# A decoder step on one core: blocks of ada_w in pairs behind every second gemm block

## The chip, the cores and the metric

One core of one Trainium2 chip. The metric is the device time of one launch in microseconds (us). The names are the profile's: PE is TensorE, PEld its weight loads, DVE VectorE, ACT ScalarE, POOL GpSimd, SP SyncE, the engine that issues the weight loads. Lines such as L488 are of the kernel before.

## The reference

One inference step of a decoder with two layers, for a prompt of 256 tokens and 8 samples of 8 tokens, 320 tokens in all, in float32, with a width of 2048. Layer 0 mixes tokens by retention with 8 heads, layer 1 by pooling over windows. The core of it:

```python
cs = jax.nn.silu(c)
for i in range(DEPTH):
    mod = cs @ ada_w[i] + ada_b[i]
    sh1, sc1, g1, sh2, sc2, g2 = jnp.split(mod, N_ADA, axis=-1)
    h = rmsnorm(x, norm_mix_g[i]) * (1.0 + sc1[:, None]) + sh1[:, None]
    ...
    x = x + g1[:, None] * out
    h = rmsnorm(x, norm_ffn_g[i]) * (1.0 + sc2[:, None]) + sh2[:, None]
    x = x + g2[:, None] * swiglu(h, ffn_w_in[i], ffn_w_out[i])
```

`c` has 9 rows (the prompt and 8 samples), and `ada_w` is 2048 x 12288 for each layer, 384 blocks of 512 KB where all other weights together have 792.

## The kernel before, in words

All weights stream from HBM once, in blocks of 512 x 256 float32 (512 KB), into a ring of four slots, `raw`. There are two kinds of block.

A **gemm block** is a piece of a weight that all 320 tokens need. ACT copies it to a rounded high half (`split`, L488), DVE subtracts to get the low half (`split`, L731), and PE multiplies high by high, low by high and high by low: 24 matmuls of 320 columns (`gemm`, L1168 to L1170). The halves have four slots of their own (`SPLIT_SLOTS`), so ACT and DVE may be up to four blocks ahead of PE. A raw slot of a gemm block is free when DVE has made the low half.

An **ada block** is a piece of `ada_w`. PE multiplies it as it is with the 9 rows of silu(c), four matmuls side by side on a quarter of the array each (`ada_block`, L1183; the profile has eight records of them a block). Its raw slot is free when PE has done so. Four ada blocks make a strip's sum: ACT copies it out (`copy_ada`, L497), PE folds the four quarters together and turns them (`fold_ada`, L1197), DVE adds the bias (`take_mod`).

A lap is eight gemm blocks, and its half, four gemm blocks, is a strip. 64 ada blocks run by themselves at the start (16 strips of four), and 320 are spread over the laps: behind each gemm block of two laps of every head's three, and of both w_in laps of every step of the first FFN (11 steps of 512 hidden columns) and of the first step of the second FFN. The laps with w_out, the laps for the retention gates and the rest of the second FFN have none.

Each engine runs a program of its own, written out by hand. SP issues loads in order; before each it waits for the block that held the slot four loads earlier (L279). `load_block` (L287) issues a gemm block and then the ada block that is owed to the gemm block before, so an ada block's load stands one gemm block late: g0 g1 a0 g2 a1 g3 a2. `pass_block` (L116) keeps the other engines' count of the ring, `unit`, in step with that.

ACT's `lap` (L508) splits block k of the lap and, after the split of k == 6, copies the sum of the lap's first strip; the sum of the second strip is copied after the split of k == 2 of the next lap (`pend`). PE's `lap16` (L1201) does a gemm block, then, in the first block of a strip (k == 0), the fold of the strip before, and then the ada block. In the heads the folds stand a lap later (`beside`).

```python
                    if (k == 2 and pend) or (k == 6 and ada):
                        copy_ada()
```

POOL loads and stores the retention states, 1 MB at a time, four each way in every head. A norm stands ahead of every mixer, FFN and the end; before it, ACT and DVE split the first blocks of the lap that follows (`split_ahead`, L518).

Of the kernel before, what the change touches and what calls it, by code (L numbers as in the profile page):

```python
# [108 lines left out]
class Counts:  # L109


    def __init__(self, *names):
        self.n = dict.fromkeys(names, 0)
        self.owed = False
# [14 lines left out]
def with_ada(ada, k):  # L129

    return "now" if ada == "end" and k == 7 else bool(ada)


def decoder_step(nc, a, o):

    with ExitStack() as ctx:
# [122 lines left out]

        w_in, w_out = a["ret_w_in"][0], a["ret_w_out"][0]  # L260
# [8 lines left out]
        def _(sp):  # L269
# [15 lines left out]
            owed = []  # L285

            def load_block(src, ada=None, now=False):  # L287

                load("gemm", src)
                if owed:  # L290
                    load_ada(owed.pop())
                if now:
                    load_ada(ada)
                elif ada is not None:
                    owed.append(ada)

            def load_ada(layer):

                first = layer * 6 * DC // 2
                load("ada", block_of(a["ada_w"][layer], (C.n["ada"] % 4) * 512, C("adas", -first) * BN))  # L300
                if C.n["ada"] % 4 == 0:
                    C.n["adas"] += 1

            def load_k16(w, cols, ada=None, end=False):
                for n in range(8):
                    load_block(block_of(w, 512 * (n % 4), cols[n // 4]), ada, now=end and n == 7)
# [25 lines left out]
            def feed_forward(layer, i, ada, out=True, end=False):  # L332
# [4 lines left out]
                load_k16(w1, [i * 512 + DFF, i * 512 + DFF + BN], ada=ada, end=end)  # L337
# [7 lines left out]
            feed_forward(1, 0, 1, out=False, end=True)  # L345
# [114 lines left out]
        def _(act):  # L460
            C = Counts("unit", "gemm", "adas", "head", "y")
# [20 lines left out]
            def split(ada):  # L482

                s = C.n["gemm"] % SPLIT_SLOTS
# [3 lines left out]
                A(w_hi[s][:, :, :], raw[C.n["unit"] % RAW_SLOTS][:, :, :], ACT.Copy).then_inc(hi_done, 1)  # L488
                C.pass_block(ada)
                C.n["gemm"] += 1  # L490
# [17 lines left out]
            def lap(posts, ada=False, pend=False, ahead=0):  # L508

                for k in range(8):  # L510
                    if k >= ahead:
                        split(with_ada(ada, k))
# [5 lines left out]
            def split_ahead(ada):  # L518
                for _ in range(AHEAD - 1):
                    split(ada)  # L520
# [9 lines left out]
            def norm(n, gain, mod=None, shift=None, ada=False):  # L530
# [7 lines left out]
                if mod is not None:  # L538
                    split(ada)
# [28 lines left out]
            C.n["unit"] = 8  # L568
            for _ in range(2):
                copy_ada()  # L570
            for _ in range(1, ADA0 // 2):
                C.n["unit"] += 8
                for _ in range(2):
                    copy_ada()
            split_ahead(ada=True)
# [48 lines left out]
            def head(first=False, second=False, steps=True, last=False):  # L624
# [7 lines left out]
                if last:  # L632
                    for k in range(8):
                        split(False)
# [18 lines left out]
            split(False), split(False)  # L653
            round_y(0, h_hi), round_y(1, h_hi)
            for _ in range(6):
                split(False)


            def feed_forward(first=False, ada=False, ahead=0, end=False):
                lap({3: [] if first else [lambda: round_y(1)], 7: [lambda: finish_gate(0)]},  # L660
                    ada=ada, pend=ada and not first, ahead=ahead)
                if first:
                    lap({3: [lambda: finish_gate(1)], 7: [lambda: round_y(0)]}, ada="end" if end else ada, pend=ada)
# [4 lines left out]
            split_ahead(ada=True)  # L668
# [7 lines left out]
            split_ahead(ada=False)  # L676
# [10 lines left out]
            for c in range(0, DC, 2):  # L687
# [5 lines left out]
                if c in (6, 10):  # L693
                    stage_history(c // 4 + 1)
                    split(False)
                    split(False)


            split_ahead(ada=True)
# [12 lines left out]
        def _(dve):  # L712
# [13 lines left out]
            def split(ada):  # L726
# [3 lines left out]
                slot = C.n["unit"] % RAW_SLOTS  # L730
                V.tensor_tensor(w_lo[s][:, :, :], raw[slot][:, :, :], w_hi[s][:, :, :].bitcast(F32), ALU.subtract)\  # L731
                    .then_inc(lo_done, 1)
                C.pass_block(ada)
                C.n["gemm"] += 1

            C.n["unit"] = 0
# [13 lines left out]
            def lap(posts, ada=False, pend=False, ahead=0, take=True):  # L750

                for k in range(8):
                    if k >= ahead:
                        split(with_ada(ada, k))
# [5 lines left out]
            def split_ahead(ada):  # L760
                for _ in range(AHEAD - 1):
                    split(ada)
# [8 lines left out]
            def norm(n, gain, mod=None, shift=None, scale=None, ada=False):  # L771
# [4 lines left out]
                if mod is not None:  # L776
                    split(ada)
# [87 lines left out]
            C.n["unit"] = 8  # L865
# [5 lines left out]
            for _ in range(1, ADA0 // 2):  # L871
                C.n["unit"] += 8
                for _ in range(2):
                    take_mod()
            split_ahead(ada=True)
# [130 lines left out]
            def out_between_steps():  # L1006

                for _ in range(4):
                    split(False)
                update(0)  # L1010
                dve.wait_ge(mod_act, C("head") * 2 + 2)
                for s in range(4):
                    if s:
                        split(False)
# [3 lines left out]
                split(False)  # L1018
# [8 lines left out]
            split(False)  # L1027
            residual(4, mods[0], G1, -4)
            step_E()
            split(False)  # L1030
            residual(5, mods[0], G1, -4)
            step_F(h_hi, h_lo)
            split(False)
            residual(6, mods[0], G1, -4)
            split(False)
# [4 lines left out]
            for s in range(1, 5):  # L1040
                split(False)
# [12 lines left out]
            def feed_forward(mod, first=False, ada=False, ahead=0, end=False):  # L1054
# [5 lines left out]
                lap(posts, ada="end" if end else ada, pend=ada and first)  # L1060
# [7 lines left out]
            split_ahead(ada=True)  # L1068
# [7 lines left out]
            split_ahead(ada=False)  # L1076
# [8 lines left out]
            for c in range(0, DC, 2):  # L1085
# [38 lines left out]
                if g < 3:  # L1124
                    split(False)
                    split(False)
# [4 lines left out]
            split_ahead(ada=True)  # L1131
# [18 lines left out]
        def _(pe_):  # L1150
            C = Counts("unit", "gemm", "ada", "adas", "folds", "strip", "head", "y")
# [6 lines left out]
            def gemm(chunks, first, last, hi=h_hi, lo=h_lo, ada=False):  # L1158
# [15 lines left out]
                return C.pass_block(ada)  # L1174

            def ada_block(distance):

                s, k = (C.n["unit"] + distance) % RAW_SLOTS, C.n["ada"] % 4
                pe_.wait_ge(raw_landed[s], C("unit", distance, RAW_SLOTS) * 16 + 16)
# [88 lines left out]
            def ada_strip():  # L1268
                for _ in range(4):
                    ada_block(0)  # L1270
                    C.n["unit"] += 1
# [154 lines left out]
            def feed_forward(fresh=None, ada=False, end=False):  # L1426
# [4 lines left out]
                lap16(ada="end" if end else ada, pend=ada and first)  # L1431
# [78 lines left out]
```

## Time and profile before

| what | value |
|---|---|
| median of 3 runs | 3615.2 us (3613.59 to 3617.3) |
| the profiled execution | 3613.97 us |
| its span, first to last instruction | 3612.1 us |
| DVE busy | 49% of the span |
| ACT busy | 30% |
| weight loads by SP | 1176 of 512 KB; its queue moved 619.26 MB |

The busy time of an engine is a share of the span and says nothing by itself of what the end waits for. The list of waits names the releaser of each wait of an engine; the chain of waits follows the work that ended last backwards; the timeline gives single instructions in order, where equal ones that follow each other are merged (xN), and the brackets behind some tell how long the engine idled before and what ended that. The granted clock of TensorE stands at one of two levels, 1.0 (2.4 GHz) and 0.5 (1.2 GHz).

### The profile page before, as it was taken

How to read it: one execution, taken by the hardware profiler on the slowest of the kernel's cores; microseconds unless marked ns; L12 is line 12 of the kernel's file. 1: busy time of each engine (PE TensorE's matmuls, PEld its weight loads, DVE VectorE, ACT ScalarE, POOL GpSimd, SP SyncE). 2: the span in 40 equal slices, each digit the busy share in tenths (PEclk: the TensorE clock that was granted, in tenths of full speed). 3: DMA queues.
4: the chain of work that ended last, by engine and by line, in shares of the span. 5: the costliest groups of instructions: out<-in, count | busy, mean ns of one | idle time of the engine just before them, and what ended most of it. 6: DMA issues, size and time to landing. Idle time of an engine off the chain costs nothing.

```text
span 3612.1 us, 54972 instructions
## 1 busy us (share of the span) xinstructions
PE 3406.6 (94%) x23769; PEld 3075.9 (85%) x23769; DVE 1758.3 (49%) x2693; ACT 1099.7 (30%) x1364; POOL 95.2 (3%) x149
## 2 busy tenths in 40 slices
PE   6699999999999987999999999997599999999997
PEld 2388888889888877888999999997589999999997
DVE  0333645636447367444444444445845445555555
ACT  0222233222332223322222222333333333333333
POOL 0000000000000000000000000000200000000000
PEclk6599999999999998999999999998699999999998
DMA  8676677686776755766666666664164444444442
GB/s 255 203 251 197 203 228 255 212 261 199 229 254 213 254 191 170 239 219 208 212 214 208 215 210 211 213 212 148 48 206 151 152 148 150 150 148 152 150 149 75
DMA packets 644098, 701.11 MB, mean 194 GB/s; under 512 B 21117, under 2 KB 623549, under 8 KB 643529
## 3 DMA queue, kind: packets, MB, share of 16 engines
q1 hardware_dynamic: 622400, 619.26, 53.6%
q0 software_dynamic: 20512, 74.97, 6.4%
q8 instruction: 188, 3.08, 0.4%
q10 hardware_dynamic: 946, 3.37, 0.3%
q14 instruction: 52, 0.43, 0.0%
HBM read 656.04 MB, written 41.48 MB: 193 GB/s over the span
## 4 chain that ended last, share of the span: by engine, by line
PE 87%; DMA 5%; DVE 5%; ACT 1%; issue 1%; SPq 0%; POOL 0%; POOLq 0%; ACTq 0%; DVEq 0%
PE pair L1168 26%; PE pair L1170 25%; PE pair L1169 25%; PE adab L1183 5%; DMA sb_raw<-in_ada_w 4%; DMA sb_raw<-in_ret_w_in 1%; DVE sb_silu_g L774 1%; DVE sb_w_lo L731 1%; PE m L1156 1%; PE m L1355 1%; PE m L1321 1%; DVE sb_big L983 1%; PE pair L1156 1%; PE m L1197 0%; PE m L1351 0%
## 5 line engine op out<-in xcount | busy, mean ns | idle before, releaser
L731 DVE TENSOR_TENSOR sb_w_lo<-sb_raw,sb_w_hi 128x1024 fp32r<-128x1024 f32 x792 | 965.5, 1223 | 1370.5 <-ACT sb_w_hi L488 1367.3
L488 ACT ACTIVATE sb_w_hi<-sb_raw 128x1024 fp32r<-128x1024 f32 x792 | 839.0, 1060 | 2066.4 <-PE pair L1170 1033.8
L1168 PE MATMUL pair<-sb_h_hi,sb_w_hi 128*128 128x320 f32 x4480 | 1425.7, 318 | 38.8 <-DVE sb_h_lo L813 19.5
L1170 PE MATMUL pair<-sb_h_hi,sb_w_lo 128*128 128x320 f32 x4480 | 1390.3, 310 | 0.0
L1169 PE MATMUL pair<-sb_h_lo,sb_w_hi 128*128 128x320 f32 x4480 | 1389.6, 310 | 0.0
L1168 PEld LDWEIGHTS pair<-sb_h_hi,sb_w_hi 128*128 128x128 f32 x4480 | 847.4, 189 | 156.0 <-issue 98.8
L1169 PEld LDWEIGHTS pair<-sb_h_lo,sb_w_hi 128*128 128x128 f32 x4480 | 848.3, 189 | 0.0
L1170 PEld LDWEIGHTS pair<-sb_h_hi,sb_w_lo 128*128 128x128 f32 x4480 | 847.1, 189 | 0.0
L1168 PE MATMUL pair<-sb_y_hi,sb_w_hi 128*128 128x320 f32 x1856 | 581.4, 313 | 11.1 <-DVE sb_y_lo L971 11.1
L1169 PE MATMUL pair<-sb_y_lo,sb_w_hi 128*128 128x320 f32 x1856 | 575.5, 310 | 0.0
L1170 PE MATMUL pair<-sb_y_hi,sb_w_lo 128*128 128x320 f32 x1856 | 575.3, 310 | 0.0
L1168 PEld LDWEIGHTS pair<-sb_y_hi,sb_w_hi 128*128 128x128 f32 x1856 | 350.8, 189 | 24.0 <-DVE sb_y_lo L971 11.9
L1169 PEld LDWEIGHTS pair<-sb_y_lo,sb_w_hi 128*128 128x128 f32 x1856 | 350.9, 189 | 0.2 <-issue 0.2
L1170 PEld LDWEIGHTS pair<-sb_y_hi,sb_w_lo 128*128 128x128 f32 x1856 | 350.7, 189 | 0.0
L1183 PE MATMUL adab<-sb_raw,sb_csT 128*32 128x256 f32 x3072 | 269.9, 431 | 35.2 <-DMA sb_raw<-in_ada_w 25.6
L836 DVE SCALAR_TENSOR_TENSOR sb_X<-pair,sb_mod,sb_X 128x256 f32<-128x256 f32 x304 | 133.1, 479 | 106.7 <-PE pair L1170 105.1
L1183 PEld LDWEIGHTS adab<-sb_raw,sb_csT 128*32 128x32 f32 x3072 | 65.6, 114 | 128.8 <-issue 65.8
L836 DVE SCALAR_TENSOR_TENSOR sb_X<-pair,sb_big,sb_X 128x256 f32<-128x256 f32 x176 | 77.1, 479 | 97.5 <-PE pair L1170 97.5
L497 ACT ACTIVATE sb_ada_sb<-adab 128x256 f32<-128x256 f32 x96 | 35.7, 371 | 165.2 <-PE adab L1183 133.0
L374 POOL TENSOR_TENSOR sb_rstd<-sb_var,sb_minus_half 128x2 f32<-128x2 f32 (+1 forms) x21 | 15.8, 751 | 2587.8 <-DVE sb_var L789 2305.0
L621 ACT ACTIVATE sb_y_hi<-sb_rot 128x640 fp32r<-128x640 f32 x58 | 42.9, 739 | 128.2 <-DVE sb_rot L1051 94.8
L842 DVE TENSOR_TENSOR sb_X<-sb_X,sb_sample_tmp 128x128 f32<-128x128 f32 x248 | 72.4, 292 | 8.6
(173 smaller groups left out, 1437.1 us busy)
## 6 DMA issues: line engine op xcount, KB each, us to landing
sb_raw<-in_ada_w SPq DMA_DIRECT2D x384, 512.0 KB, 4.1
sb_raw<-in_ffn_w_in SPq DMA_DIRECT2D x352, 512.0 KB, 4.2
sb_raw<-in_ret_w_in SPq DMA_DIRECT2D x192, 512.0 KB, 5.4
sb_raw<-in_ffn_w_out SPq DMA_DIRECT2D x176, 512.0 KB, 3.5
sb_big<-in_state_ret POOLq DMA_DIRECT2D x32, 1024.0 KB, 8.3
sb_raw<-in_ret_w_out SPq DMA_DIRECT2D x64, 512.0 KB, 4.2
out_state_ret_sample<-sb_big POOLq DMA_DIRECT2D x32, 1024.0 KB, 5.8
out_state_ret_prompt<-sb_o_s POOLq DMA_DIRECT2D x8, 512.0 KB, 4.9
```

The source lines that it names most:

```text
L488: A(w_hi[s][:, :, :], raw[C.n["unit"] % RAW_SLOTS][:, :, :], ACT.Copy).then_inc(hi_done, 1)
L621: A(hi[:, 2 * j:2 * j + 2, :], y[:, :, :], ACT.Copy).then_inc(y_rounded, 1)
L731: V.tensor_tensor(w_lo[s][:, :, :], raw[slot][:, :, :], w_hi[s][:, :, :].bitcast(F32), ALU.subtract)\
L774: V.tensor_reduce(silu_g[:, q, :], scratch[:, 4 * q:4 * q + 4, :].rearrange("p c t -> p t c"), axis=AX.X, op=ALU.add).then_inc(n_part, 1)
L836: V.scalar_tensor_tensor(X[:, 2 * s + c, 0:TP], pair[j][:, c, 0:TP], gate[:, chunk + 2 * s + c, 0:1], X[:, 2 * s + c, 0:TP], ALU.mult, ALU ...
L842: V.tensor_tensor(x, x, sample_tmp[:, j, :, :], ALU.add).then_inc(pair_free[j], 1)
L983: last = V.scalar_tensor_tensor(s, s, by, four[j][:, :], ALU.mult, ALU.add)
L1156: return nc.tensor.transpose(out, src, ident[0:rows, 0:rows])
L1168: MM(out, wh, hi[:, c, :], start=first and k == 0, stop=False)
L1169: MM(out, wh, lo[:, c, :], start=False, stop=False)
L1170: ins = MM(out, wl, hi[:, c, :], start=False, stop=last and k == BK - 1)
L1183: ins = MM(adab[KPAD * j:KPAD * j + KPAD, 0:BN], csT[:, 4 * k + j, :], raw[s][:, j, :], start=k == 0, stop=k == 3)
```

## The change

Ada blocks run in pairs: behind every second gemm block of a lap with ada (k odd) PE does two of them. The loads stand in the order in which PE uses the blocks: g0 g1 a0 a1 g2 g3 a2 a3. The ring keeps its four slots. In place of the running count `unit`, a table of places (`ring_places`) tells every engine where in the ring its next gemm or ada block stands. ACT's copies, PE's folds and DVE's `take_mod` stay where they were.

```diff
-    def pass_block(self, ada):
-        self.n["unit"] += 1 + int(self.owed)
-        self.owed = bool(ada) and ada != "now"
-        self.n["unit"] += int(ada == "now")
-        return 1 if self.owed else -1
...
+def ring_places():
+    head = [True, True, False]
+    laps = head + (head + [False]) * (H - 1) + [False]
+    laps += [True, True] + [True, False, True] * (FF_STEPS - 1) + [False] + [False]
+    laps += [True, True] + [False] * 3 * (FF_STEPS - 1) + [False]
+    place = 4 * ADA0
+    gemms, adas = [], list(range(4 * ADA0))
+    for n, ada in enumerate(laps):
+        for k in range(8):
+            gemms.append(place)
+            place += 1
+            if k % 2 and ada:
+                adas += range(place, place + 2)
+                place += 2
+    return gemms, adas
...
-            def load_block(src, ada=None, now=False):
+            def load_block(src, ada=None):
                 load("gemm", src)
-                if owed:
-                    load_ada(owed.pop())
-                if now:
+                if C.n["gemm"] % 2 == 0 and ada is not None:
+                    load_ada(ada)
                     load_ada(ada)
-                elif ada is not None:
-                    owed.append(ada)
...
-                act.wait_ge(raw_landed[C.n["unit"] % RAW_SLOTS], C("unit", 0, RAW_SLOTS) * 16 + 16)
+                s, (lap, slot) = C.n["gemm"] % SPLIT_SLOTS, divmod(gemm_place[C.n["gemm"]], RAW_SLOTS)
+                act.wait_ge(raw_landed[slot], lap * 16 + 16)
...
-                        distance = gemm(range(4 * k, 4 * k + 4), k == 0, k == 3, ada=with_ada(ada, 4 * j + k))
+                        gemm(range(4 * k, 4 * k + 4), k == 0, k == 3)
                         if folds and k == 0 and (pend if j == 0 else ada):
                             fold_ada()
-                        if ada:
-                            ada_block(distance)
+                        if ada and k % 2:
+                            ada_block()
+                            ada_block()
```

How the rows move, at three places of the first FFN. First SP, in a lap with ada. `raw0` to `raw3` are the slots, `ada_done` counts ada blocks that PE has done, `lo_done` low halves that DVE has made. Before:

```order
L280 DMA sb_raw2<-in_ada_w 128x4x256 [waits ada_done]
L280 DMA sb_raw3<-in_ffn_w_in 128x4x256 [waits lo_done]
L280 DMA sb_raw0<-in_ada_w 128x4x256 [waits ada_done]
L280 DMA sb_raw1<-in_ffn_w_in 128x4x256 [waits lo_done]
L280 DMA sb_raw2<-in_ada_w 128x4x256 [waits ada_done]
L280 DMA sb_raw3<-in_ffn_w_in 128x4x256 [waits lo_done]
```

With the change:

```order
L288 DMA sb_raw0<-in_ffn_w_in 128x4x256 [waits lo_done]
L288 DMA sb_raw1<-in_ffn_w_in 128x4x256 [waits lo_done]
L288 DMA sb_raw2<-in_ada_w 128x4x256 [waits ada_done]
L288 DMA sb_raw3<-in_ada_w 128x4x256 [waits ada_done]
L288 DMA sb_raw0<-in_ffn_w_in 128x4x256 [waits lo_done]
L288 DMA sb_raw1<-in_ffn_w_in 128x4x256 [waits lo_done]
```

Two gemm loads now follow two ada loads, each of which waits for the ada block of two places earlier among the ada blocks.

Second PE, at the first gemm block of a strip, where the fold (L1197, then L1189) stands. Before:

```order
L1168 MATMUL pair<-sb_h_hi,sb_w_hi 128x320
L1169 MATMUL pair<-sb_h_lo,sb_w_hi 128x320
L1170 MATMUL pair<-sb_h_hi,sb_w_lo 128x320
L1197 MATMUL m<-sb_table,sb_ada_sb 128x9 x2
L1183 MATMUL adab<-sb_raw,sb_csT 32x256 x4
L1168 MATMUL pair<-sb_h_hi,sb_w_hi 128x320
```

With the change:

```order
L1161 MATMUL pair<-sb_h_hi,sb_w_hi 128x320
L1162 MATMUL pair<-sb_h_lo,sb_w_hi 128x320
L1163 MATMUL pair<-sb_h_hi,sb_w_lo 128x320
L1189 MATMUL m<-sb_table,sb_ada_sb 128x9 x2
L1161 MATMUL pair<-sb_h_hi,sb_w_hi 128x320
```

And with the change at the end of the gemm block that follows:

```order
L1161 MATMUL pair<-sb_h_hi,sb_w_hi 128x320
L1162 MATMUL pair<-sb_h_lo,sb_w_hi 128x320
L1163 MATMUL pair<-sb_h_hi,sb_w_lo 128x320
L1175 MATMUL adab<-sb_raw,sb_csT 32x256 x8
L1161 MATMUL pair<-sb_h_hi,sb_w_hi 128x320
```

The fold stays behind the first gemm block; the first ada block of the strip goes from there to behind the second, where it is one of two.

Third ACT, at the end of a lap with ada, with the change (`raw_landed0` tells that slot 0's load has landed):

```order
L493 ACTIVATE sb_w_hi0<-sb_raw0 128x1024 [waits gemm_done,raw_landed0]
L493 ACTIVATE sb_w_hi1<-sb_raw1 128x1024 [waits gemm_done,raw_landed1]
L493 ACTIVATE sb_w_hi2<-sb_raw0 128x1024 [waits gemm_done,raw_landed0]
L501 ACTIVATE sb_ada_sb<-adab 128x256 [waits ada_folded,ada_done]
L493 ACTIVATE sb_w_hi3<-sb_raw1 128x1024 [waits gemm_done,raw_landed1]
```

Nothing moved here but the numbers of the slots: the copy (L497 before, L501 now) stands behind the split of the third gemm block of the strip that follows (k == 6 for the strip of k 0 to 3), as before.

## Rows read from the trace of the kernel before

**Rows 1.** The page, part 1: busy time and share of the span.

```profile
PE 3406.6 (94%) x23769; PEld 3075.9 (85%) x23769; DVE 1758.3 (49%) x2693; ACT 1099.7 (30%) x1364; POOL 95.2 (3%) x149
```

**Rows 2.** PE's waits: line, releaser, us in total, times, longest us.

```profile
PE adab L1183 <- DMA sb_raw<-in_ada_w: 25.6, 37, 3.5
...
PE m L1197 <- ACT sb_ada_sb L497: 9.3, 18, 0.7
```

**Rows 3.** The chain of waits, two folds of the first FFN: start us, us.

```profile
2076.66 0.34 PE m L1197 x4
...
2094.14 0.34 PE m L1197 x4
```

**Rows 4.** Timeline of PE around one ada block of the first FFN.

```profile
2000.29 0.31 PE L1170 MATMUL pair<-sb_h_hi,sb_w_lo 128*128 128x320 f32 x1
2000.53 0.64 PE L1183 MATMUL adab<-sb_raw,sb_csT 128*32 128x256 f32 x8
...
2001.35 0.31 PE L1169 MATMUL pair<-sb_h_lo,sb_w_hi 128*128 128x320 f32 x1
...
2004.57 0.31 PE L1170 MATMUL pair<-sb_h_hi,sb_w_lo 128*128 128x320 f32 x1
```

**Rows 5.** Timeline of SP and of PE at the start, ada blocks alone.

```profile
40.23 2.93 SPq L280 DMA_DIRECT2D sb_raw<-in_ada_w  x4
...
39.09 3.64 PE L1183 MATMUL adab<-sb_raw,sb_csT 128*32 128x256 f32 x32
...
44.19 1.08 PE L1183 MATMUL adab<-sb_raw,sb_csT 128*32 128x256 f32 x8
46.04 1.08 PE L1183 MATMUL adab<-sb_raw,sb_csT 128*32 128x256 f32 x8 [0.77 <-DMA sb_raw<-in_ada_w]
47.55 1.08 PE L1183 MATMUL adab<-sb_raw,sb_csT 128*32 128x256 f32 x8 [0.42 <-DMA sb_raw<-in_ada_w]
```

**Rows 6.** Timeline of one strip's end in the first FFN, SP, PE and ACT.

```profile
2068.73 0.37 SPq L280 DMA_DIRECT2D sb_raw<-in_ada_w  x1
2069.14 0.51 SPq L280 DMA_DIRECT2D sb_raw<-in_ffn_w_in  x1
...
2072.31 0.64 PE L1183 MATMUL adab<-sb_raw,sb_csT 128*32 128x256 f32 x8
2073.01 0.37 SPq L280 DMA_DIRECT2D sb_raw<-in_ada_w  x1
...
2073.84 1.06 ACT L488 ACTIVATE sb_w_hi<-sb_raw 128x1024 fp32r<-128x1024 f32 x1 [2.87 <-DMA sb_raw<-in_ffn_w_in]
2074.80 0.37 ACT L497 ACTIVATE sb_ada_sb<-adab 128x256 f32<-128x256 f32 x1
...
2076.50 0.51 PE L1197 MATMUL m<-sb_table,sb_ada_sb 128*128 128x9 f32 x4
```

**Rows 7.** Timeline of PE behind three gaps.

```profile
217.53 0.99 PE L1183 MATMUL adab<-sb_raw,sb_csT 128*32 128x256 f32 x8 [2.55 <-ACT sb_ada_sb L497]
...
238.65 0.64 PE L1183 MATMUL adab<-sb_raw,sb_csT 128*32 128x256 f32 x8 [1.94 <-ACT sb_ada_sb L497]
...
2472.01 0.64 PE L1168 MATMUL pair<-sb_y_hi,sb_w_hi 128*128 128x320 f32 x1 [6.19 <-DVE sb_y_lo L971]
```

**Rows 8.** Stretches: us, busy of PE, PEld, DVE, ACT, POOL, granted clock, DMA.

```profile
39.00:44.00 5.00, 4.50 (x37) 2.15 (x36) 0.82 (x1) 0.38 (x1) 0.00 (x0) 0.50 0.52 165
217.70:221.00 3.30, 3.30 (x17) 2.56 (x10) 1.73 (x2) 2.11 (x6) 0.00 (x0) 0.50 0.41 123
2470.50:2477.20 6.70, 5.19 (x19) 5.20 (x20) 0.83 (x1) 0.59 (x1) 0.00 (x0) 0.50 0.41 137
```

**Rows 9.** Timeline of POOL, SP and ACT in a head, with a state load.

```profile
588.54 0.76 POOL L387 DMA_DIRECT2D sb_big<-in_state_ret  x1 [16.20 <-PE pair L1170]
...
589.29 0.51 SPq L280 DMA_DIRECT2D sb_raw<-in_ret_w_in  x1
...
597.17 1.07 ACT L488 ACTIVATE sb_w_hi<-sb_raw 128x1024 fp32r<-128x1024 f32 x1 [6.20 <-DMA sb_raw<-in_ret_w_in]
```

More of the change, by code:

```diff
@@ L302, in load_ada, with load_k16 @@
                     C.n["adas"] += 1
-            def load_k16(w, cols, ada=None, end=False):
+            def load_k16(w, cols, ada=None):
                 for n in range(8):
-                    load_block(block_of(w, 512 * (n % 4), cols[n // 4]), ada, now=end and n == 7)
+                    load_block(block_of(w, 512 * (n % 4), cols[n // 4]), ada)
             def load_k4(w, row):
@@ L330, in _, with feed_forward @@
             load_k4(w_out, (H - 1) * DV)
-            def feed_forward(layer, i, ada, out=True, end=False):
+            def feed_forward(layer, i, ada, out=True):
                 w1, w2 = a["ffn_w_in"][layer], a["ffn_w_out"][layer]
@@ L344, in _ @@
                 load_block(block_of(a["pool_w"][0, s // 2], 0, BN * (s % 2)))
-            feed_forward(1, 0, 1, out=False, end=True)
+            feed_forward(1, 0, 1, out=False)
             feed_forward(1, 1, None)
@@ L460, in _ @@
         def _(act):
-            C = Counts("unit", "gemm", "adas", "head", "y")
+            C = Counts("gemm", "adas", "head", "y")
             A = nc.scalar.activation
@@ L511, in lap @@
                     if k >= ahead:
-                        split(with_ada(ada, k))
+                        split()
                     if (k == 2 and pend) or (k == 6 and ada):
@@ L516, in lap, with split_ahead @@
                         post()
-            def split_ahead(ada):
+            def split_ahead():
                 for _ in range(AHEAD - 1):
-                    split(ada)
+                    split()
             def copy_out(n):
@@ L538, in norm @@
                 if mod is not None:
-                    split(ada)
+                    split()
                 if n == 2:
@@ L565, in norm @@
                         A(h_hi[:, 4 * q:4 * q + 4, :], scratch[:, 4 * q:4 * q + 4, :], ACT.Copy).then_inc(n_hi, 1)
-            C.n["unit"] = 8
-            for _ in range(2):
+            for _ in range(ADA0):
                 copy_ada()
[L571 to L575, printed above, removed]
+            split_ahead()
             norm(0, GAIN_MIX, mods[0], SH1, ada=True)
@@ L662, in feed_forward @@
                 if first:
-                    lap({3: [lambda: finish_gate(1)], 7: [lambda: round_y(0)]}, ada="end" if end else ada, pend=ada)
+                    lap({3: [lambda: finish_gate(1)], 7: [lambda: round_y(0)]}, ada=ada, pend=ada)
                 else:
@@ L694, in _ @@
                     stage_history(c // 4 + 1)
-                    split(False)
-                    split(False)
-            split_ahead(ada=True)
+                    split()
+                    split()
+            split_ahead()
             norm(3, GAIN_FFN + DC, mods[1], SH2, ada=True)
@@ L753, in lap @@
                     if k >= ahead:
-                        split(with_ada(ada, k))
+                        split()
                     for post in posts.get(k, ()):
@@ L776, in norm @@
                 if mod is not None:
-                    split(ada)
+                    split()
                 if n == 1:
@@ L870, in _ @@
             take_mod()
[L871 to L875, printed above, removed]
+            for _ in range(2, ADA0):
+                take_mod()
+            split_ahead()
             dve.wait_ge(mod_dve, ADA0)
@@ L1040, in _ @@
             for s in range(1, 5):
-                split(False)
+                split()
                 residual(s, mods[0], G1)
@@ L1059, in feed_forward @@
                     posts.update(out_tail(mod, G2))
-                lap(posts, ada="end" if end else ada, pend=ada and first)
+                lap(posts, ada=ada, pend=ada and first)
             def last_out(mod, pend=False):
@@ L1150, in _ @@
         def _(pe_):
-            C = Counts("unit", "gemm", "ada", "adas", "folds", "strip", "head", "y")
+            C = Counts("gemm", "ada", "adas", "folds", "strip", "head", "y")
             MM = nc.tensor.matmul
@@ L1156, in turn, with gemm @@
                 return nc.tensor.transpose(out, src, ident[0:rows, 0:rows])
-            def gemm(chunks, first, last, hi=h_hi, lo=h_lo, ada=False):
+            def gemm(chunks, first, last, hi=h_hi, lo=h_lo):
                 p, s = C.n["strip"] % 2, C.n["gemm"] % SPLIT_SLOTS
@@ L1430, in feed_forward @@
                     ff_out(pend=ada, since=2)
-                lap16(ada="end" if end else ada, pend=ada and first)
+                lap16(ada=ada, pend=ada and first)
             def ff_out(pend=False, since=0):
```

70 lines of the change are left out of this document (31 added, 39 removed).

## The prediction, made before any run of the change

> **What bounds the kernel now.** I read the page first: TensorE (PE) is busy 94% of the span [rows 1]. The list of PE's waits is short and small [rows 2]: 25.6 us in 37 waits for ada_w blocks to land, and 9.3 us in 18 waits of the fold for the copy of the ada_w sums. So PE is the bound, and loads, ScalarE (ACT) and VectorE (DVE) run beside it. The chain of waits says the same of the first FFN: from one fold to the next (2076.66 to 2094.14, 17.48 us, a strip of four gemm blocks and four ada blocks) it holds nothing but PE's work [rows 3]. A change pays here if it shortens PE's own work, and costs if it makes something else late.
>
> **What an ada block costs, single and in a run.** Below, a strip has gemm blocks g0 to g3 and ada blocks a0 to a3, the next one g4 to g7 and a4 to a7. Matmuls of a gemm start (2004.57 - 2001.35) / 22 = 0.146 us apart; over an ada block the starts go from 2000.29 to 2001.35, so the block costs 1.06 - 2 x 0.146 = 0.77 us [rows 4]. In a run of ada blocks each further one adds (3.64 - 1.08) / 3 = 0.85 us at the half clock of that stretch [rows 5, 8], which I halve to 0.43 us for the full one. The rest, 0.34 us, is entering and leaving the four-part matmuls, and the change pays it once a pair. Of 384 ada blocks 64 run ahead of the laps; 320 make 160 pairs: 64 in the heads, 88 in the first FFN, 8 in the second. Gain 160 x 0.34 = **54 us**, all of it on the path. Bounds: 0, if a block costs as much in a pair, to 54.
>
> **What the new order makes late.** SP issues in order, and each load waits until its slot of four is free. Before, g6 stands behind a4, which waits for a2 on PE. After, the order is g4 g5 a4 a5 g6 g7: g6 stands behind a5, which waits for **a3**, the last ada block of the strip, to finish on PE. ACT's program is unchanged: it copies the strip's sums only after the split of g6 (k == 6), and PE folds the copy right after g4. So everything from a3's end to the copy is now a chain, and PE has only g4 to put beside it.
>
> The chain, from the start of a3, by the rows of one strip's end [rows 6]. SP issues the freed load 0.70 us after (2072.31, 2073.01); a4 goes out one block earlier, at 0.70 - 0.43 = 0.27, then a5, then g6. In the row the second load of a burst lands 5.11 us after the burst's first issue (2068.73; ACT takes it up at 2073.84); a third adds one transfer, 1.51 us (blocks taken the moment they land, 46.04 and 47.55 [rows 5]). So g6 lands at 0.27 + 5.11 + 1.51 = 6.89. The copy starts 0.96 us after the split does (2073.84, 2074.80) and takes 0.37; with 0.05 to PE the fold can start at 8.27. PE reaches it 4.19 us after a3's start (2072.31, 2076.50), now as before. **Stall 4.1 us.** Bounds: if the third load landed with the second, 2.6; by the burst of four at the start, whose third block is taken up 7.32 us after the first issue (40.23, 47.55), 4.8. I take 4.1, since the 1.51 spacing holds in the longest burst that there is.
>
> How often: at each strip whose next gemm blocks still carry ada blocks. First FFN: 44 strips, of which 11 stand before a lap without ada (10 before a w_out lap between, the last one at the end): 33. Second FFN: 3 of 4. So 36 x 4.1 = **+148 us** (94 to 173). The wait does not die out: each strip's g6 is behind that strip's own a3, however far the loads were ahead before.
>
> The 12 strips before a lap without ada: there the block in question waits only for a2, goes out at 0.27 and lands first of its burst, 5.11 - 1.51 = 3.6 later; the fold can start at 0.27 + 3.6 + 0.96 + 0.37 + 0.05 = 5.25, stall 1.1. 12 x 1.1 = **+13 us** (0 to 24).
>
> **The clock.** A PE gap of 2.55 us ended at 217.53, and the next 3.3 us ran at half clock, 1.2 of 2.4 GHz; a gap of 6.19 us brought 6.7 us of it; a gap of 1.94 us stands without one [rows 7, 8]. The new stalls lie between the first two. Work of 3.3 us at half clock loses at most 1.65 us; as part of the slow stretch can fall into the gap itself I take 1.5. 36 x 1.5 = **+54 us** (0, if none falls, to 36 x 3.35 = 121, if each is like the longest). The Trainium skill weighs this differently ("TensorE: Matmul & The Clock Gate", Part 1, What's actually happening): for modelling, the cost of warming up is under 1% of a typical kernel's span. By that the term would be at most 36 us and the sum at most 3784. Here the trace does not agree with a single warm-up: gaps of 2.55 and 6.19 us brought a slow stretch each [rows 7, 8].
>
> **The retention heads.** They fold a lap later, so the chain above does not stop PE there. But g4 goes out behind a3, which waits for a1: PE now has two gemms and two ada blocks to cover landing, split and low half where it had three of each. In the first FFN the same shortfall stands just ahead of the fold and is part of the stall already counted. In the heads, a 1 MB state load in the way makes a gemm load take 597.17 - 589.29 = 7.9 us [rows 9] where 2073.84 - 2069.14 = 4.7 is usual [rows 6], 3.2 more. Four such loads fall in the ada laps of each head; the small steps between laps give PE other work. I take one uncovered load of 2.5 us a head, 8 x 2.5 = **+20 us** (0 to 32 x 3.2 = 102).
>
> **Norms.** Ahead of norms 1 and 3 ACT splits three blocks before it may square X. The third, g2, now waits for two ada loads ahead of it and for g0's slot to be split; one load of 3.6 us later each, 2 x 3.6 = **+7 us** (0 to 10). Ahead of norm 0 the ada strips hide it. The numbers of SP, ACT and DVE instructions do not change, nor do their lengths: cost nothing. The copy of the next strip's first a4 is asked for one gemm later than before, which is free.
>
> **Sum**, against the profiled execution's own 3614.0: 3614 - 54 + 148 + 13 + 54 + 20 + 7 = 3802. The median of the runs, 3615.2, is 1 us above that execution, so I forecast **3800 us**.
>
> **Rivals.** *The clock holds* at the stalls, or falls at half of them: 3800 - 54 = 3746, or 3773. Against it: 2.55 us was enough once. For it: the stall could be nearer 2.6, and 1.94 did nothing. *The slow clock is long*, as after 6.19 us: 36 x (3.35 - 1.5) more, 3867. *The heads run into the state loads* at half of their chances: 51 instead of 20, 3831; all, 3882. *Pairs save nothing*: 3854; nothing in the trace shows a pair at full clock. The one on the **other side**: *the copy is never late*. Then PE keeps its bound, the pairs are worth their 54 us, and the time is 3560. It decides at a copy that ends within 4.1 us of a3's start, so at g6 landing by 2.8, 1.7 us after its own issue; in the rows the first of a burst needs 3.6, alone in its queue. It would need SP to issue g6 before a3 is done, and its program order excludes that. Between: stalls of a size of the gain, 1.5 us each, would give no change; that needs g6 by 4.3, before even the second load of a burst (5.4). That the change does not do what it says is no case: the order of SP and PE shows pairs.
>
> **Chances.** Forecast 0.54; clock holds 0.20; slow clock long 0.12; heads or pairs worse 0.09; never late 0.03; no change 0.02. The range reaches from the clock that holds with a stall somewhat short (3746 less 36 x 0.6, 3725) to the long slow clock (3867, so 3870). A measurement here tells 0.2% (7 us) from no change: faster 0.03, same 0.02, slower 0.95.
>
> **What would show it.** In the list of PE's waits the fold waiting for the copy (sb_ada_sb), some 48 times and about 160 us, in place of 9.3; a fold-to-fold time of about 17.5 + 4.1 - 0.7 = 20.9 us, or 22.4 with the slow clock, where 17.48 stood; ACT's copy 8 us after the strip's last ada block; two ada blocks in a run 0.43 us longer than one; stretches of the first FFN at a granted clock of 0.5. The prediction is wrong if the fold finds its copy done, if g6 lands within 3 us of a3, or if the first FFN grows by much less than 130 us.

## The result and the profile after

| kernel | median, us | runs | ratio to before, 95% interval |
|---|---|---|---|
| before, beside it | 3614.39 | 3611.13 to 3617.3 | 1 |
| the change | 3853.06 | 3845.18 to 3862.44 | 1.0662 [1.0635, 1.0688] |

The change makes the kernel 239 us slower. The profiled execution took 3862.44 us, with a span of 3860.6. Of the four executions each of e2 and e7 below one was slow (3963.81 and 5491.92 us, at a mean granted clock of 0.82 and 0.56) and is left out of their medians and ratios. In the kernel of the change ACT splits in L493 and copies a strip's sum in L501, DVE makes low halves in L730, PE's gemm is L1161 to L1163, its ada blocks L1175, its fold L1189, and SP issues in L288.

The page of the change, part 1 (busy time) and the shares of the chain of waits:

```profile
PE 3446.2 (89%) x23769; PEld 3162.9 (82%) x23769; DVE 1760.3 (46%) x2693; ACT 1098.8 (28%) x1364; POOL 95.2 (2%) x149
...
PE 67%; DMA 20%; DVE 7%; ACT 3%; issue 2%; SPq 1%; POOL 0%; POOLq 0%; ACTq 0%; DVEq 0%
```

PE's busy time rose from 3406.6 us [rows 1] to 3446.2 with the same 23769 instructions: part of them ran more slowly. The chain, which between the two folds of [rows 3] held PE alone, now spends 20% of the span on DMA, where the same line of the page of before has 5%:

```profile
PE 87%; DMA 5%; DVE 5%; ACT 1%; issue 1%; SPq 0%; POOL 0%; POOLq 0%; ACTq 0%; DVEq 0%
```

PE's list of waits (line, releaser, us in total, times, longest us):

```profile
PE m L1189 <- ACT sb_ada_sb L501: 108.7, 52, 5.2
PE pair L1161 <- DVE sb_w_lo L730: 67.6, 49, 2.4
PE m L1225 <- DVE sb_silu_g L770: 59.4, 20, 11.0
PE adab L1175 <- DMA sb_raw<-in_ada_w: 28.5, 44, 2.1
...
PE adab L1175 <- ACT sb_ada_sb L501: 11.5, 9, 2.1
```

The fold waits for the copy 52 times, 108.7 us, where 9.3 us in 18 times stood [rows 2]. The second row hardly existed before (1.6 us, once): the gemm block ahead of the fold waits for its low half. The wait for ada blocks to land stayed (25.6 us before [rows 2], 28.5 now).

The chain of waits over one strip of the first FFN, from one fold to the next (start us, us, what):

```profile
1841.87 1.02 PE m L1189 x4
...
1849.14 1.04 PE adab L1175 x16
1850.19 0.02 issue
1850.21 0.49 SPq L288
1850.69 0.04 issue
1850.74 6.21 DMA sb_raw<-in_ffn_w_in
1856.94 0.02 issue
1856.97 1.07 ACT sb_w_hi L493
1858.03 0.02 issue
1858.06 1.24 DVE sb_w_lo L730
1859.31 5.96 DMA sb_raw<-in_ffn_w_in
...
1866.26 0.38 ACT sb_ada_sb L501
1866.63 0.04 issue
1866.68 1.02 PE m L1189 x4
```

Fold to fold it is 24.81 us here, where 17.48 stood [rows 3]; on average over the 44 strips of the first FFN it is (1353.7 - 1133.6) / 44 = 5.0 us more than before. Two loads stand in the chain, one behind the other. The first, issued at 1850.74 behind two ada loads, is g4; it lands 6.21 us later. The second is g6, the block behind whose split the copy stands; the ring has it in g4's slot, so it goes out when DVE has made g4's low half. The same strip in the timeline, SP, PE and ACT (start us, us, engine, line, operation, idle time before it and what ended that):

```profile
1857.31 1.07 PE L1175 MATMUL adab<-sb_raw,sb_csT 128*32 128x256 f32 x16
1858.01 0.92 SPq L288 DMA_DIRECT2D sb_raw<-in_ada_w  x2
1859.31 1.71 SPq L288 DMA_DIRECT2D sb_raw<-in_ffn_w_in  x2
...
1859.34 0.42 PE L1161 MATMUL pair<-sb_h_hi,sb_w_hi 128*128 128x320 f32 x1 [0.96 <-DVE sb_w_lo L730]
...
1865.30 1.06 ACT L493 ACTIVATE sb_w_hi<-sb_raw 128x1024 fp32r<-128x1024 f32 x1 [5.93 <-DMA sb_raw<-in_ffn_w_in]
1866.26 0.37 ACT L501 ACTIVATE sb_ada_sb<-adab 128x256 f32<-128x256 f32 x1
...
1866.68 1.02 PE L1189 MATMUL m<-sb_table,sb_ada_sb 128*128 128x9 f32 x4 [3.55 <-ACT sb_ada_sb L501]
```

The last pair of the strip (a2, a3) runs from 1857.31; SP issues a4 and a5 at 1858.01 and g6 behind them; ACT takes g6 up at 1865.30 and copies at 1866.26; PE, which has had only g4 to do, idles 0.96 us ahead of g4 and 3.55 us ahead of the fold. Then the clock falls. Stretches of the change (us, busy of PE, PEld, DVE, ACT and POOL, granted clock, DMA share, GB/s): the time behind this fold, and 1000 us inside the first FFN:

```profile
1866.60:1872.00 5.40, 5.32 (x21) 5.33 (x22) 3.88 (x4) 1.82 (x3) 0.00 (x0) 0.50 0.02 3
1450.00:2450.00 1000.00, 875.03 (x6107) 811.30 (x6105) 360.58 (x527) 245.60 (x270) 0.00 (x0) 0.94 0.56 180
```

Behind the gap PE works at half clock. In the same 1000 us of the kernel before PE was busy nearly throughout, at a clock of 1.00:

```profile
1450.00:2450.00 1000.00, 999.26 (x7332) 904.93 (x7331) 437.60 (x645) 297.24 (x327) 0.00 (x0) 1.00 0.67 215
```

**Where the 248 us went**, by the times at which the same gemm block starts in the two profiled executions: the first FFN 1133.6 to 1353.7, +220.1 us; the first step of the second FFN 74.1 to 91.7, +17.6; the retention heads 1184.7 to 1187.6, +2.8; the stretches around norms 1 and 3 +3.8 and +3.1; the rest +1.1. Inside the first FFN, PE's idle time (the gaps of over 0.15 us between its records) grew from 37.9 to 201.6 us, +163.7, and the time at half clock from 44.8 to 217.1 us, +172.3. These two counts are used for each experiment below.

### The profile page after: what moved, and what is told of

It is laid out like the page before. It is cut to its first block, busy times and chain, and to the rows that moved or that the text cites. A ratio compares the mean times of both kernels' runs of the same rounds, so it can differ in the third digit from the quotient of the medians.

```text
span 3860.6 us, 54972 instructions
## 1 busy us (share of the span) xinstructions
PE 3446.2 (89%) x23769; PEld 3162.9 (82%) x23769; DVE 1760.3 (46%) x2693; ACT 1098.8 (28%) x1364; POOL 95.2 (2%) x149
## 4 chain that ended last, share of the span: by engine, by line
PE 67%; DMA 20%; DVE 7%; ACT 3%; issue 2%; SPq 1%; POOL 0%; POOLq 0%; ACTq 0%; DVEq 0%
PE pair L1161 20%; PE pair L1162 19%; PE pair L1163 19%; DMA sb_raw<-in_ffn_w_in 11%; DMA sb_raw<-in_ret_w_in 5%; PE adab L1175 3%; DVE sb_w_lo L730 3%; DMA sb_raw<-in_ada_w 3%; ACT sb_w_hi L493 2%; DVE sb_silu_g L770 1%; DMA sb_raw<-in_ffn_w_out 1%; SPq L288 1%; PE m L1189 1%; PE m L1347 1%; PE m L1149 1%
## 5 line engine op out<-in xcount | busy, mean ns | idle before, releaser
L730 DVE TENSOR_TENSOR sb_w_lo<-sb_raw,sb_w_hi 128x1024 fp32r<-128x1024 f32 x792 | 966.4, 1223 | 1631.2 <-ACT sb_w_hi L493 1622.0
L1161 PE MATMUL pair<-sb_h_hi,sb_w_hi 128*128 128x320 f32 x4480 | 1440.6, 322 | 105.6 <-DVE sb_w_lo L730 67.6
L493 ACT ACTIVATE sb_w_hi<-sb_raw 128x1024 fp32r<-128x1024 f32 x792 | 838.3, 1059 | 2350.4 <-PE pair L1163 1000.0
L1162 PE MATMUL pair<-sb_h_lo,sb_w_hi 128*128 128x320 f32 x4480 | 1416.0, 316 | 0.0
L1163 PE MATMUL pair<-sb_h_hi,sb_w_lo 128*128 128x320 f32 x4480 | 1416.0, 316 | 0.0
L1161 PEld LDWEIGHTS pair<-sb_h_hi,sb_w_hi 128*128 128x128 f32 x4480 | 872.5, 195 | 161.7 <-DVE sb_w_lo L730 92.7
L1162 PEld LDWEIGHTS pair<-sb_h_lo,sb_w_hi 128*128 128x128 f32 x4480 | 872.2, 195 | 0.0
L1163 PEld LDWEIGHTS pair<-sb_h_hi,sb_w_lo 128*128 128x128 f32 x4480 | 870.0, 194 | 0.0
L1161 PE MATMUL pair<-sb_y_hi,sb_w_hi 128*128 128x320 f32 x1856 | 584.3, 315 | 38.1 <-issue 16.0
L1163 PE MATMUL pair<-sb_y_hi,sb_w_lo 128*128 128x320 f32 x1856 | 578.4, 312 | 0.0
L1161 PEld LDWEIGHTS pair<-sb_y_hi,sb_w_hi 128*128 128x128 f32 x1856 | 353.8, 191 | 51.7 <-issue 31.3
L1163 PEld LDWEIGHTS pair<-sb_y_hi,sb_w_lo 128*128 128x128 f32 x1856 | 353.9, 191 | 0.0
L1175 PE MATMUL adab<-sb_raw,sb_csT 128*32 128x256 f32 x3072 | 235.7, 422 | 41.1 <-DMA sb_raw<-in_ada_w 28.5
L1175 PEld LDWEIGHTS adab<-sb_raw,sb_csT 128*32 128x32 f32 x3072 | 81.4, 114 | 138.6 <-DMA sb_raw<-in_ada_w 65.6
L1189 PEld LDWEIGHTS m<-sb_table,sb_ada_sb 128*128 128x128 f32 x256 | 43.3, 239 | 131.9 <-ACT sb_ada_sb L501 131.9
L1189 PE MATMUL m<-sb_table,sb_ada_sb 128*128 128x9 f32 x256 | 48.0, 297 | 108.9 <-ACT sb_ada_sb L501 108.7
```

What stands on the lines that cost most here:

```text
L493: A(w_hi[s][:, :, :], raw[slot][:, :, :], ACT.Copy).then_inc(hi_done, 1)
L1161: MM(out, wh, hi[:, c, :], start=first and k == 0, stop=False)
L1162: MM(out, wh, lo[:, c, :], start=False, stop=False)
L1163: ins = MM(out, wl, hi[:, c, :], start=False, stop=last and k == BK - 1)
L1175: ins = MM(adab[KPAD * j:KPAD * j + KPAD, 0:BN], csT[:, 4 * k + j, :], raw[s][:, j, :], start=k == 0, stop=k == 3)
L1189: ins = MM(bank[:, NC9 * c:NC9 * c + NC9], ada_sb[:, P * c:P * c + P], fold, start=True, stop=True)
```

## The experiments

**Theory A**: the copy is late since it stands behind the split of g6, whose load is issued behind a load that waits for the strip's own last ada block. **Theory B**: the bursts of loads, or the pairs themselves, cost the time. A third question was what the half clock costs by itself. Each diff is against the kernel of the change, unless it says otherwise.

### e1: the copy one split earlier

```diff
-                    if (k == 2 and pend) or (k == 6 and ada):
+                    if (k == 1 and pend) or (k == 5 and ada):
```

> The change, but ACT copies a strip's sum one block earlier in its program, after the splits of k == 5 and k == 1 instead of 6 and 2, so that the copy no longer stands behind a block whose load waits for the strip's last ada block. Theory A (the copy's chain): the fold's waits for the copy, 109 us now, go below 15 us, the slow clock in the first FFN goes with them, and the time falls to about 3650 us; what is left over 3614 are the short waits of gemm blocks for their low half (68 us now) less the gain of the pairs. Theory B (PE has too little ahead of it in general, the copy is only where it shows first): the waits move to the low halves, which grow by as much, and the time stays over 3800 us.

Measured: 3696.41 us, ratio 1.0218 [1.0202, 1.0234]. The kernel gets 157 us faster by this one line. PE's list of waits, the two rows that the change had made:

```profile
PE pair L1161 <- DVE sb_w_lo L730: 75.8, 60, 2.3
...
PE m L1189 <- ACT sb_ada_sb L501: 8.6, 17, 0.5
```

The fold's wait for the copy is down from 108.7 to 8.6 us, less than before [rows 2]: the place of the copy made it. The wait of g4 for its low half stays (75.8 us), and with it some 80 us over before. That part is larger than expected: g4 stands as third in a burst behind two ada loads whatever the copy does.

### e2: pairs on PE, loads in the order of before

```diff
-                if C.n["gemm"] % 2 == 0 and ada is not None:
-                    load_ada(ada)
-                    load_ada(ada)
+                if owed:
+                    load_ada(owed.pop())
+                if ada is not None:
+                    owed.append(ada)
```

(with the table of places made to match).

> Half of the change: PE runs ada blocks in pairs, but the loads stand as before (each ada block one gemm block late: g0 g1 a0 g2 a1 g3 a2). Theory A: g6 now stands behind a4, which waits for a2, and a2 ends only 0.43 us before a3 when they run as a pair; but g6 is the second load of its burst, not the third, and so lands some 2 us earlier than in the change: the fold waits about 2 us instead of 4, the gaps are near where the clock falls or not, and the time is about 3740 us (3700 to 3780). If the order of the loads alone made the loss, 3560 to 3620; if the pairs alone made it, 3850.

Measured: 3815.95 us, ratio 1.0549 [1.0519, 1.0579]; slower than expected. PE's list of waits, fold and ada blocks:

```profile
PE m L1194 <- ACT sb_ada_sb L506: 119.8, 62, 5.2
...
PE adab L1180 <- DMA sb_raw<-in_ada_w: 38.3, 53, 3.1
```

The old order of the loads does not save it. Here only a4 stands ahead of g6, but a4 waits for a2, and in a pair a2 ends right ahead of a3; before, a gemm block lay between them. At the 33 strips of the first FFN whose next gemm blocks carry ada blocks, SP issues g6 at a median of 0.66 us after a3's start, where it was 3.17 us ahead of it before, and the fold starts 6.84 us after a3 instead of 4.19. So the two halves of the change make the same stall each for itself: the pairs by moving a2 next to a3, the loads by putting a5 ahead of g6.

### e3: the new order of loads, ada blocks one by one

```diff
-                        if ada and k % 2:
-                            ada_block()
+                        if ada:
                             ada_block()
```

> The other half: loads in the order of the change (g0 g1 a0 a1 g2 g3), but PE runs each ada block behind its own gemm block, as before. Theory A: g6 still stands behind a5, which waits for a3, so the fold waits as in the change, the gain of the pairs (54 us forecast) is gone, and a4, which comes right behind g4 and the fold, waits with them: 3830 to 3890 us. If the pairs on PE made the loss, about 3614.

Measured: 3900.14 us, ratio 1.0786 [1.0769, 1.0803]. PE's list of waits:

```profile
PE m L1189 <- ACT sb_ada_sb L501: 115.2, 53, 3.8
...
PE adab L1175 <- ACT sb_ada_sb L501: 49.2, 17, 5.7
```

The new order alone is the slowest of all. The fold waits as in the change, and a second wait grows: an ada block stands right behind g4, the first of the next strip, and may not write the bank before the copy has emptied it. All 17 of these waits stand in the heads, where the folds come a lap later: 1070.5 to 1127.2 us for the heads behind the first three laps. In the change the first ada block of a strip comes behind g5, and the same row there has 11.5 us in 9. This run also shows the forecast's release by itself: at 31 of the 33 strips of the first FFN g6 goes out 1.11 us after a3's start, right behind a5, with g4's low half made earlier; the fold then starts 7.24 us (median) after a3's start and waits 98.1 us in all, 3.0 a strip.

### e4: the change with each pair's loads one pair of gemm blocks later

The order of the loads is g0 g1 g2 g3 a0 a1 g4 g5 a2 a3; PE and the copy stay as in the change.

```diff
-                if C.n["gemm"] % 2 == 0 and ada is not None:
-                    load_ada(ada)
-                    load_ada(ada)
+                if C.n["gemm"] % 2 == 0:
+                    if owed:
+                        load_ada(owed[0])
+                        load_ada(owed.pop())
+                    if ada is not None:
+                        owed.append(ada)
```

> Pairs on PE as in the change, but each pair of ada loads stands one pair of gemm loads later: g0 g1 g2 g3 a0 a1 g4 g5 a2 a3. g6 then stands behind a3's load, which waits for a1, some 8 us earlier, and the copy stays behind the split of g6. Theory A: no wait of the fold, no slow clock, the pairs' gain is whole: 3560 to 3580 us, faster than before. Theory B (four slots are too few for pairs, whatever the order): over 3614 us, with waits for low halves or for ada blocks to land.

Measured: 3563.59 us, ratio 0.9854 [0.9838, 0.9871]: 1.5% faster than the kernel before. Its list of PE's waits, the row of the fold; the timeline of one strip, SP, PE and ACT; and the same 1000 us as above:

```profile
PE m L1197 <- ACT sb_ada_sb L509: 8.6, 17, 0.5
```

```profile
1844.47 0.51 PE L1197 MATMUL m<-sb_table,sb_ada_sb 128*128 128x9 f32 x4
...
1851.29 1.12 SPq L291 DMA_DIRECT2D sb_raw<-in_ffn_w_in  x2
...
1856.76 1.07 PE L1183 MATMUL adab<-sb_raw,sb_csT 128*32 128x256 f32 x16
1857.09 1.06 ACT L501 ACTIVATE sb_w_hi<-sb_raw 128x1024 fp32r<-128x1024 f32 x1 [6.33 <-DMA sb_raw<-in_ffn_w_in]
1858.05 0.36 ACT L509 ACTIVATE sb_ada_sb<-adab 128x256 f32<-128x256 f32 x1
...
1861.38 0.51 PE L1197 MATMUL m<-sb_table,sb_ada_sb 128*128 128x9 f32 x4
```

```profile
1450.00:2450.00 1000.00, 994.81 (x7440) 931.84 (x7440) 452.60 (x678) 303.61 (x333) 0.00 (x0) 1.00 0.68 217
```

SP issues g6 (with g7) at 1851.29, 5.5 us ahead of the strip's last pair; the copy is done 3 us before PE comes to the fold. With groups of two ada and two gemm loads in the queue, with pairs and with the copy where it was, the stall is gone: pairs in four slots cost no time in themselves, and that part of Theory B falls. The run does not test bursts to the end, since none of its 88 groups of the first FFN went out within 1.6 us, where 39 did in the change. That the stall needs no burst of four is shown by e2 and e6, where the block behind whose split the copy stands goes out right behind a single ada load. Fold to fold takes 1861.38 - 1844.47 = 16.91 us, where 17.48 stood [rows 3]. That gives the price of a pair without anything late: (17.48 - 16.91) / 2 = 0.29 us saved.

### e5: PE kept at work in the wait

```diff
                         if folds and k == 0 and (pend if j == 0 else ada):
+                            if ada:
+                                for _ in range(21):
+                                    MM(mbank[2][:, 0:T], h_hi[:, 0, 0:P], h_hi[:, 0, :], start=True, stop=True)
                             fold_ada()
```

> The kernel of the change, with 21 matmuls of 320 columns (some 3.07 us at full clock) into an unused bank of PSUM ahead of each fold of a lap with ada (36 places, 110 us of added PE work at full clock). They do nothing for the result; they stand where PE otherwise waits for the copy. Theory A (the idle wait costs twice: the gap, and the half clock behind it, some 85 us in all): the wait is filled, the granted clock stays at 1.0 through most of the first FFN, and the time falls, although PE does more, by some 40 us or more, to 3765 to 3815; the fold's wait for the copy falls from 108.7 us to under 40. Theory B (the half clock costs nothing of its own, since PE would wait for the loads anyway): 3850 to 3890, the filling is at best free.

Measured: 3828.0 us, ratio 1.0595 [1.0579, 1.0611]. The page's part 1, PE's list of waits, and the 1000 us:

```profile
PE 3494.3 (91%) x24525; PEld 3211.3 (84%) x24525; DVE 1760.3 (46%) x2693; ACT 1098.7 (29%) x1364; POOL 94.9 (2%) x149
```

```profile
PE pair L1161 <- DVE sb_w_lo L730: 74.4, 50, 2.9
...
PE m L1189 <- ACT sb_ada_sb L501: 22.2, 37, 1.9
```

```profile
1450.00:2450.00 1000.00, 929.66 (x6795) 866.90 (x6795) 364.59 (x531) 248.61 (x274) 0.00 (x0) 0.99 0.57 183
```

With 756 more matmuls the kernel is 25 us faster than the change; the two intervals lie apart. So the half clock costs time of its own (the rival, that it costs nothing, falls), but the gain is below the range expected. In the first FFN 33 x 3.07 = 101 us of work came in where only 73.8 us of idle time went, so some 27 us of it filled nothing; the gap ahead of g4 was left, and 79.9 us at half clock remain (44.8 before). The stretch became 30.5 us shorter; so 101 - 73.8 + 30.5 = 58 us came from 137.2 us less at half clock, 0.42 us each.

### e6: the kernel before, the copy one split later

Against the kernel before:

```diff
-                    if (k == 2 and pend) or (k == 6 and ada):
+                    if (k == 3 and pend) or (k == 7 and ada):
```

> The kernel before, untouched but for ACT's copy of a strip's sum, one split later (k == 7 and k == 3 in place of 6 and 2). No pairs, no new order of loads. Theory A (what costs is that the copy stands behind a block whose load waits for the strip's own last ada block): g7 is issued behind a5, which waits for a3, so the copy ends some 7.2 us after a3's start where PE is at the fold after 4.2: 3.0 us at some 36 to 48 strips, 108 to 144 us, and with the half clock behind them 3740 to 3840. The list of PE's waits shows the fold behind the copy with 70 us or more in place of 9.3. Theory B (pairs or bursts of loads are needed for the stall): 3614 to 3640.

Measured: 3878.26 us, ratio 1.0735 [1.0715, 1.0754]; slower than the change itself. PE's list of waits, and one strip's end in the timeline of SP, ACT and PE:

```profile
PE m L1197 <- ACT sb_ada_sb L497: 124.2, 54, 4.5
PE adab L1183 <- ACT sb_ada_sb L497: 57.8, 17, 5.3
```

```profile
1909.48 0.37 SPq L280 DMA_DIRECT2D sb_raw<-in_ada_w  x1
1909.89 0.51 SPq L280 DMA_DIRECT2D sb_raw<-in_ffn_w_in  x1
...
1914.59 1.06 ACT L488 ACTIVATE sb_w_hi<-sb_raw 128x1024 fp32r<-128x1024 f32 x1 [3.23 <-DMA sb_raw<-in_ffn_w_in]
1915.55 0.36 ACT L497 ACTIVATE sb_ada_sb<-adab 128x256 f32<-128x256 f32 x1
...
1915.97 0.61 PE L1197 MATMUL m<-sb_table,sb_ada_sb 128*128 128x9 f32 x4 [2.84 <-ACT sb_ada_sb L497]
```

No pair and no new order is needed: a5 and behind it g7 go out when a3 is done, ACT takes g7 up 4.7 us after its issue, and the fold waits 2.84 us. At the 33 strips the fold starts 7.38 us (median) after a3's start, where 7.2 was expected, and the waits add up to 106.6 us, 3.2 each, where 3.0 was expected. The first FFN grew by 176.6 us. The expectation, 3740 to 3840, left the heads out; they grew by 73.8 us through the second wait that e3 showed, the ada block behind g4 waiting for the copy.

This run also prices the half clock with no pairs in it: +176.6 us with +105.4 us idle and +152.6 us at half clock, so (176.6 - 105.4) / 152.6 = **0.47 us lost for each us at half clock**.

### e7: e4 with the copy one split earlier

The edit of e1 on e4.

> Run e4 (pairs, each pair's loads one pair of gemm blocks late) with ACT's copy one split earlier (k == 5 and k == 1). Theory A: in e4 the copy is in time already (8.6 us of waits in all), so at most those 8.6 us are to be had, and ACT's copy may now hold up the split that follows it: 3555 to 3575, no difference from e4 that matters. Rival: ACT, which now waits for the ada blocks of PE before it may split on, delays the low halves: 3580 to 3620.

Measured: 3570.54 us, ratio 0.9868 [0.9847, 0.9888]; the interval overlaps that of e4. Its row of the fold's waits is that of e4, 8.6 us in 17: the copy is in time already, and where it stands no longer matters. e4 is the version to keep.

### The sum over the experiments

The first FFN of each, from the profiled executions. The price of a pair (88 here, 0.29 us) is from e4, the price of half clock (0.47) from e6; none of the five rows below went into either.

| kernel | idle, us more | half clock, us more | idle + 0.47 x half, less 25 where there are pairs | first FFN, us more |
|---|---|---|---|---|
| the change | 163.7 | 172.3 | 220 | 220.1 |
| e1 | 75.0 | 32.1 | 65 | 66.3 |
| e2 | 127.4 | 209.5 | 201 | 203.4 |
| e3, no pairs | 116.1 | 189.8 | 205 | 203.5 |
| e5, with 101 us of added work | 89.9 | 35.1 | 182 | 189.6 |

Idle time, half clock and pairs account for the change and for e1 to e3 within 3 us, and for e5 within 8.

## Why the prediction was right, and where its sum was off

The forecast was 3800 us in 3725 to 3870; the median is 3853, above the forecast and nearer the upper end. The mechanism is the one forecast, shown from both sides: e1 and e4 take the copy's lateness away, e3 shows it with the release by a3, and e6 makes it in the kernel before. The terms, forecast and measured:

| term | forecast | measured | from |
|---|---|---|---|
| 160 pairs | -54 | -46 | 160 x 0.29 (e4) |
| stalls at strips, all kinds | +148 + 13 | +167 | idle: 137.5 at 33 strips, 16.0 at 10, 13.7 in the second FFN |
| other idle time of the first FFN | 0 | +10 | 163.7 - 137.5 - 16.0 |
| half clock | +54 | +87 | 0.47 x (172.3 + 12.6 in the second FFN) |
| heads | +20 | +21 | +2.8, and 64 pairs' 18.6 |
| norms | +7 | +7 | +3.8 + 3.1 |

**The term that was too small is the clock.** The prediction took 1.5 us a strip, from 3.3 us at half clock and 1.65 us lost in them, less a part that falls into the gap, and none at the strips before a lap without ada. Measured at the 33 strips are 143.4 us at half clock, 4.3 a strip; each costs 0.47 us (e6), so 2.0 a strip, with only 9.2 of the 143.4 us inside the gaps themselves; and the 10 strips with the short stall brought 20.5 us more. e6, with one gap of 3.2 us a strip where the change has two, brought as much (146.8 us in 33), so it is not the second gap that made the difference. The median lies between the forecast and its rival of the long slow clock (3867), nearer the rival. The Trainium skill ("TensorE: Matmul & The Clock Gate", Part 1, What's actually happening) has the cost of warming up, in a passage on a kernel's start, under 1% of a typical kernel's span. Here the half clock behind the stalls costs 87 us of 3860.6, 2.3%: as a bound on this term, which the prediction made of it, the sentence fails, as [rows 7, 8] had let one expect.

**The stall.** Forecast 4.1 us at each strip before more ada blocks; measured as idle time 137.5 / 33 = 4.2. That these agree is in part luck, since the way there differs in two links. g6 lands later, 7.51 us after a3's start (median) where 6.89 was forecast: the third load of its burst lands 7.27 us after the burst's first issue, not 6.62. And a link was missing: in 29 of the 33 strips SP issues g6 0.03 us after DVE has made g4's low half, so what releases g6 there is the slot of g4, as the chain shows at 1859.31, some 0.9 us (median) after a5's issue has ended, and not a3. It seems to cost little: in the four other strips g6 goes out right behind a5 and lands 7.0 to 8.0 us after the burst's first issue, no sooner. No run takes this second release away and leaves the first; e3, where a3 is the release, has most of the fold's wait without it. The fold starts 9.0 us (mean) after a3's start, 4.8 later than the 4.2 of before; 4.2 of these are idle, 1.4 of them ahead of g4, and part of the rest is g4 itself, which in 9 of the 33 strips runs at half clock and takes 1.5 us longer. The 10 strips before a lap without ada measured 16.0 / 10 = 1.6 us, where 1.1 was forecast.

**The pairs** save 0.29 us each instead of 0.34: the price of a further block in a run was halved from a stretch at half clock [rows 5, 8], and the pair at full clock shows it 1.07 - 0.64 = 0.43 us longer than a single one, as taken, so the rest is a matter of 0.05 us at the ends of the run.

**The heads and the norms** came out as summed, but the price of the heads was an assumption of one uncovered load each; no run here singled out the state loads. The norms' price shows in the row L1225 (59.4 us in 20 waits, 48.8 before), PE's sum of squares waiting for DVE's: at norms 1 and 3 the longest of these waits grew from 7.2 us each to 11.0 and 10.9. At norm 0, which the prediction took as hidden, it grew too, from 7.9 to 10.9, but the stretch ahead of the first gemm block did not (169.1 to 168.6 us). The other 10 us of idle time of the first FFN, which no term had, are 7.7 us in six gaps ahead of the second gemm block of a lap with w_out, ended by ACT's silu of the gates (L592), and 3.3 us more at the first block of the last such lap, which waits for DVE's low half of y (L964).

Of the signs named ahead, the fold's wait came 52 times where 48 were named, but with 108.7 us and not 160, the rest standing one gemm block earlier at the low half (67.6 us, 49 times); the copy ends 8.9 us after a3's start where 8 was named; the 33 folds that follow another with no w_out lap between stand 22.7 us apart on average (17.7 before), where 22.4 was named with the slow clock.

## What to carry to other kernels

Where one engine issues loads in program order, ask of each block whose arrival gates something not only what frees its own slot, but what every load ahead of it in the queue waits for; bringing two consumers closer together (a2 next to a3) moves that release as surely as reordering the loads does. Order of use is not the order to load in: the load that waits longest for its slot belongs behind those that can go at once, and here a lag of two blocks in the queue was the difference between 1.066 and 0.985. And a gap in PE is to be priced twice, once as idle time and once as the half clock behind it.

## What was not expected of the hardware

The length of a gap alone does not say whether the clock falls. At the 33 strips of the change all but three brought half clock; the three had 3.97 to 4.05 us of idle time each, in two gaps of at most 2.51 us. In e6, with one gap a strip, gaps of 2.69 us brought half clock and six others of 2.76 to 2.93 us did not, and in e2 one of 1.91 us brought it. What decides was not settled.

A load of 512 KB that is third in a burst of four lands later than the spacing of the start, 1.51 us [rows 5], gives. In the first FFN of the change 43 bursts went out back to back, the third load 0.96 us after the first; their landings stand at 3.62, 5.13, 7.66 and 9.04 us after the first issue (medians), so 2.5 us lie between the second and the third. In 34 more of the 88 groups the third load was issued 1.29 to 2.71 us after the first, and it landed no later, at 7.38 us (median); in the other 11, issued 7 us or more after the first, it landed at 10.5 us or later. So within the first 2.7 us its landing does not hang on its issue. The cause stays open.
